# The first four FFN gate tiles from the un-normalized sum, with a moments matrix at the turn

### Which function is being tuned?

```python
mix = mixer_merge(...)                       # ends with m @ w_o, width 1024
xp = layer_norm(ALPHA * xp + mix, ln1_g, ln1_b)
a, g = jnp.split(xp @ w_ffn_in, 2, axis=-1)  # 2 x 2816 columns
acc = conv_b + sum(conv_w[j] * ap[:, j:j + t] for j in range(3))   # ap: earlier rows, then a
h = jax.nn.gelu(acc) * g
xp = layer_norm(ALPHA * xp + h @ w_ffn_out, ln2_g, ln2_b)
```

### What does the change do?

The gate of the first four tiles (parts 0 to 3) is multiplied from the un-normalized sum times the gain. Two columns, gain and bias, are appended to the sum's 67. The result has 69 rows; its turn becomes a product with a 69 by 67 matrix (reciprocal deviation on the diagonal, minus mean and deviation below, times the same) that normalizes while it turns. For this both halves of the sum are copied out of PSUM by ScalarE, turned by TensorE, and split in high part and remainder. Parts 0 and 1 move ahead of the normalized sum's turns, parts 2 and 3 stay behind the second `ffn_in`. The statistics and the normalization read the copies. The ten products are gone.

```diff
 def gate_parts(f):
     if f < 4:
-        return [2 * f, 2 * f + 1]
+        return [2 * f, 2 * f + 1] if f else []
...
-FFN_SLABS = []
+FFN_SLABS = [gate_slab(0)]
...
# ScalarE
-            for p in gate_parts(0):
-                gate_high(p)
+            def sum_kept(j):
+
+                act.wait_ge(pe_done, after(pe_done, f"mixer summed {j}"))
+                A.activation(TG[j][0:NO, 0, :], bank(6 + j, D // 2, 0, NO), ACT.Copy).then_inc(act_done, at(act_done, f"sum kept {j}"))
+
+            def gained_high(j):
+                act.wait_ge(dve_done, after(dve_done, f"gained {j}"))
+                A.activation(SGX[:, 0, 4 * j:4 * j + 4, 0:NO], GAINED[j][:], ACT.Copy).then_inc(act_done, at(act_done, f"gained high {j}"))
+
+            A.activation(MOM_L[0:NO, 0:NO], IDENT[0:NO, 0:NO], ACT.Copy)
+            A.activation(SGX[:, 0, :, NO:], gain_and_bias, ACT.Copy).then_inc(act_done, at(act_done, "gain and bias high"))
+            gate_high(0)
+            sum_kept(0)
+            gate_high(1)
+            gained_high(0)
+            sum_kept(1)
...
+            gained_high(1)
             x2_high(0)
             x2_high(1)
...
+                if f == 0:
+                    act.wait_ge(pe_done, after(pe_done, "moments turned"))
+                    A.activation(MOM[0:NO + 2, :], bank(7, NO, 0, NO + 2), ACT.Copy).then_inc(act_done, at(act_done, "moments kept"))
                 for p in gate_parts(f + 1):
                     gate_high(p)
# VectorE
-            for j in range(2):
-                dve.wait_ge(pe_done, after(pe_done, f"mixer summed {j}"))
-                V.bn_stats(ST6[0:NO, j, :], bank(6 + j, D // 2, 0, NO)).then_inc(*step())
+            def sum_read(j):
+                dve.wait_ge(act_done, after(act_done, f"sum kept {j}"))
+                V.bn_stats(ST6[0:NO, j, :], TG[j][0:NO, 0, :]).then_inc(*step(f"sum read {j}"))
+
+            def gained(j):
+
+                dve.wait_ge(pe_done, after(pe_done, f"sum turned {j}"))
+                V.tensor_tensor(GAINED[j][:], bank4(2 + j), vec("ln1g")[:, 4 * j:4 * j + 4].unsqueeze(2).to_broadcast([P, 4, NO]), ALU.mult
+                                ).then_inc(*step(f"gained {j}"))
...
+            gate_low(0)
+            sum_read(0)
+            gained(0)
+            gained_low(0)
+            sum_read(1)
             own()
             V.bn_aggr(SM[0:NO, 65:67], ST6[0:NO, :, :].rearrange("p a b -> p (a b)")).then_inc(*step("ln1 stats"))
+            gate_low(1)
             dve.wait_ge(act_done, after(act_done, "ln1 deviation"))
             V.reciprocal(SM[0:NO, 69:70], SM[0:NO, 68:69]).then_inc(*step())
...
-            gate_low(0)
-            for j in range(2):
-                dve.wait_ge(act_done, after(act_done, f"x2 high {j}"))
-                V.tensor_tensor(X2X[:, 1, 4 * j:4 * j + 4, :], X2[:, 4 * j:4 * j + 4, :], X2X[:, 0, 4 * j:4 * j + 4, :].bitcast(F32), ALU.subtract
-                                ).then_inc(*step(f"x2 low {j}"))
-            gate_low(1)
+            gained(1)
+            V.tensor_scalar(MOM_R[0:NO, :], IDENT[0:NO, 0:NO], SM[0:NO, 69:70], None, ALU.mult).then_inc(*step())
+            V.tensor_scalar(MOM_L[0:NO, NO:NO + 1], SM[0:NO, 65:66], -1.0, None, ALU.mult).then_inc(*step())
+            V.tensor_copy(MOM_L[0:NO, NO + 1:NO + 2], SM[0:NO, 68:69]).then_inc(*step("moments"))
+            gained_low(1)
...
                 for p in gate_parts(f + 1):
                     gate_low(p)
+                for j in range(2) if f == 0 else ():
+                    dve.wait_ge(act_done, after(act_done, f"x2 high {j}"))
+                    V.tensor_tensor(X2X[:, 1, 4 * j:4 * j + 4, :], X2[:, 4 * j:4 * j + 4, :], X2X[:, 0, 4 * j:4 * j + 4, :].bitcast(F32), ALU.subtract
+                                    ).then_inc(*step(f"x2 low {j}"))
# TensorE
+            def sum_turn(j):
+                wait(f"a:sum kept {j}")
+                take((2 + j,), f"d:gained {j}")
+                for k in range(4):
+                    i = T.transpose(bank(2 + j, NO, NW * k), TG[j][0:NO, 0, P * k:P * k + P], IDENT[0:NO, 0:NO])
+                done(i, f"sum turned {j}")
...
-            for i in range(28, PARTS):
+            for i in range(28, 31):
                 mix_part(i)
-
-
-            take((0,))
-            for n in range(10):
-                T.matmul(bank(0, D // 2, 0, NO), MIXH[:, 0, :], XOX[:].rearrange("p a k c -> p (a k c)")[:, 0:D // 2], start=True, stop=True)
+            sum_turn(0)
+            mix_part(31)
+            gate_part(0)
+            sum_turn(1)
+            gate_part(1)
...
             def gate_turn(g):
                 wait(f"a:gate of tokens kept {g}")
+                if g == 0:
+                    wait("a:moments kept")
...
-                    i = T.transpose(bank(2 + g % 2, NO, NW * j), GTOK[g % 2][0:NO, P * j:P * j + P], IDENT[0:NO, 0:NO])
+                    to, of = bank(2 + g % 2, NO, NW * j), GTOK[g % 2][0:NO if g else NO + 2, P * j:P * j + P]
+                    i = T.transpose(to, of, IDENT[0:NO, 0:NO]) if g else T.matmul(to, of, MOM[0:NO + 2, :], start=True, stop=True)
...
             for f in range(FT):
                 ffn_in(f)
+                if f == 0:
+                    wait("d:moments")
+                    take((7,), "a:moments kept")
+                    done(T.matmul(bank(7, NO, 0, NO + 2), MOM_L[0:NO, :], MOM_R[0:NO, :], start=True, stop=True), "moments turned")
```

More of the change, by code:

```diff
@@ L284, in build @@
         KVG = put([P, KVL])
+        r_ukv = top[0]
         UKV = put([P, 2, 1024])
+        X2X = at_offset(r_ukv, [P, 2, KT, NO], F32R)
+        (SUM0, SUM1, MOM_L, MOM_R, MOM, end) = over(r_ukv + 2 * KT * NO * 4, [P, 4, NO], [P, 4, NO], [P, NO + 2], [P, NO], [P, NO])
+        GAINED = (SUM0, SUM1)
+        assert end <= top[0]
         IDX = put([P, 8], I32)
@@ L316, in build @@
         RQS, RQT = put([P, RH, NO]), put([P, RH, NO])
-        top[0] = r_xo + 2 * KT * NO * 4
+        top[0] = r_xo + 2 * KT * (NO + 2) * 4
         XOX = at_offset(r_xo, [P, 2, KT, NO], F32R)
-        X2X = at_offset(r_xo, [P, 2, KT, NO], F32R)
+        SGX = at_offset(r_xo, [P, 2, KT, NO + 2], F32R)
         assert r_q - 384 + 3 * D * 4 <= r_xo
@@ L541, in rope_parts @@
             return out
+        gain_and_bias = VEC[:, VOFF["ln1g"][0]:VOFF["ln1g"][0] + 2 * KT].rearrange("p (a k) -> p k a", a=2)
         def block_of(f, j):
@@ L955, in _ @@
             act.wait_ge(dve_done, after(dve_done, "ln1 shift"))
-            A.activation(TG1[0:NO, 1, :], bank(7, D // 2, 0, NO), ACT.Identity, scale=SM[0:NO, 69:70], bias=SM[0:NO, 70:71]
+            A.activation(TG1[0:NO, 1, :], TG1[0:NO, 0, :], ACT.Identity, scale=SM[0:NO, 69:70], bias=SM[0:NO, 70:71]
                          ).then_inc(act_done, at(act_done, "ln1 normed 1"))
@@ L974, in gate_tokens @@
                     act.wait_ge(pe_done, after(pe_done, f"gate turned {g - 2}"))
-                A.activation(GTOK[g % 2][0:NO, 0:n], bank(6 + g % 2, n, 0, NO), ACT.Copy).then_inc(act_done, at(act_done, f"gate of tokens kept {g}"))
+                rows = NO if g else NO + 2
+                A.activation(GTOK[g % 2][0:rows, 0:n], bank(6 + g % 2, n, 0, rows), ACT.Copy).then_inc(act_done, at(act_done, f"gate of tokens kept {g}"))
+            gained_high(1)
             x2_high(0)
@@ L1368, in gate_low, with gained_low @@
                                 ).then_inc(*step(f"gate low {p}"))
-            for j in range(2):
-                dve.wait_ge(pe_done, after(pe_done, f"mixer summed {j}"))
-                V.bn_stats(ST6[0:NO, j, :], bank(6 + j, D // 2, 0, NO)).then_inc(*step())
+            def sum_read(j):
[5 more added lines that the diff above has]
+                                ).then_inc(*step(f"gained {j}"))
+            def gained_low(j):
+                dve.wait_ge(act_done, after(act_done, f"gained high {j}"))
+                V.tensor_tensor(SGX[:, 1, 4 * j:4 * j + 4, 0:NO], GAINED[j][:], SGX[:, 0, 4 * j:4 * j + 4, 0:NO].bitcast(F32), ALU.subtract
+                                ).then_inc(*step(f"gained low {j}"))
+            dve.wait_ge(act_done, after(act_done, "gain and bias high"))
+            V.tensor_tensor(SGX[:, 1, :, NO:], gain_and_bias, SGX[:, 0, :, NO:].bitcast(F32), ALU.subtract).then_inc(*step())
+            gate_low(0)
[3 more added lines that the diff above has]
+            sum_read(1)
             own()
             V.bn_aggr(SM[0:NO, 65:67], ST6[0:NO, :, :].rearrange("p a b -> p (a b)")).then_inc(*step("ln1 stats"))
+            gate_low(1)
             dve.wait_ge(act_done, after(act_done, "ln1 deviation"))
@@ L1378, in _ @@
             V.scalar_tensor_tensor(SM[0:NO, 70:71], SM[0:NO, 65:66], -1.0, SM[0:NO, 69:70], ALU.mult, ALU.mult).then_inc(*step("ln1 shift"))
-            V.tensor_scalar(TG0[0:NO, 1, :], bank(6, D // 2, 0, NO), SM[0:NO, 65:66], SM[0:NO, 69:70], ALU.subtract, ALU.mult
+            V.tensor_scalar(TG0[0:NO, 1, :], TG0[0:NO, 0, :], SM[0:NO, 65:66], SM[0:NO, 69:70], ALU.subtract, ALU.mult
```

(40 more changed lines are left out.)

### Where does the old version spend its time?

The page is one execution under the profiler, slowest core; times in us unless marked ns, Lnnn a source line. Parts: engine busy times, 40 slices in busy tenths (PEclk is TensorE's granted clock), DMA queues, the critical chain, the costliest instruction groups (busy, mean ns, idle before and its releaser), DMA issues.

```text
span 346.1 us, 5611 instructions; the slowest of 8 cores (344.4 to 346.1 us)
## 1 busy us (share of the span) xinstructions
PE 321.2 (93%) x2178; PEld 254.7 (74%) x2178; DVE 220.4 (64%) x434; ACT 174.6 (50%) x324; POOL 6.7 (2%) x17
## 2 busy tenths in 40 slices
PE   0599999999999999998999999999999999999992
PEld 0497886799999878765766866657787777778870
DVE  1899662448324386843673467888958777777675
ACT  1565444543213475654146167479745666556560
POOL 0000000000401100000000000000000000000000
PEclk9999999999999999999999999999999999999997
DMA  7999200696296624433185999999968999999001
GB/s 174 326 347 325 110 3 0 203 293 235 90 275 210 241 100 140 153 121 124 32 294 190 266 320 335 329 340 299 362 249 266 335 333 348 329 342 350 9 1 37
DMA packets 12231, 76.49 MB, mean 221 GB/s; under 512 B 1794, under 2 KB 2434, under 8 KB 3629
## 3 DMA queue, kind: packets, MB, share of 16 engines
q1 hardware_dynamic: 11191, 71.08, 61.3%
q0 software_dynamic: 720, 4.72, 4.3%
q10 hardware_dynamic: 294, 0.33, 0.5%
HBM read 75.34 MB, written 0.79 MB: 220 GB/s over the span
## 4 chain that ended last, share of the span: by engine, by line
PE 87%; DVE 8%; DMA 2%; ACT 1%; issue 1%; DVEq 0%; ACTq 0%
PE PS L1507 14%; PE PS L1951 11%; PE PS L1995 8%; PE PS L1595 7%; PE PS L1772 4%; PE PS L1776 4%; PE PS L1773 4%; PE PS L1971 3%; PE PS L1747 3%; PE PS L1976 3%; PE PS L1967 3%; PE PS L1734 3%; PE PS L1688 2%; PE PS L1523 2%; DMA sb<-x_rows 2%; PE PS L1860 2%
## 5 line engine op out<-in xcount | busy, mean ns | idle before, releaser
L1507 PE MATMUL PS<-sb,sb 128*128 128x266 f32 (+3 forms) x312 | 48.5, 314 | 0.6 <-DVE sb L1073 0.6
L1507 PEld LDWEIGHTS PS<-sb,sb 128*128 128x128 f32 x312 | 43.8, 189 | 5.0 <-issue 1.9
L1951 PEld LDWEIGHTS PS<-sb,sb 128*128 128x128 f32 x352 | 42.6, 192 | 3.3 <-issue 0.4
L1951 PE MATMUL PS<-sb,sb 128*128 128x112 f32 (+1 forms) x352 | 42.6, 274 | 0.3 <-ACT sb L960 0.3
L1217 DVE TENSOR_TENSOR sb<-sb,sb 128x1024 fp32r<-128x1024 f32 x32 | 38.2, 1216 | 3.3 <-ACT sb L827 3.0
L1419 DVE TENSOR_TENSOR sb<-sb,sb 128x1024 fp32r<-128x1024 f32 x22 | 26.9, 1224 | 16.5 <-ACT sb L985 16.4
L985 ACT ACTIVATE sb<-sb 128x1024 fp32r<-128x1024 f32 x22 | 23.2, 1056 | 25.7 <-PE PS L1995 25.7
L827 ACT ACTIVATE sb<-sb 128x1024 fp32r<-128x1024 f32 x32 | 33.0, 1052 | 5.7 <-DMA sb<-w_all 3.6
L1995 PE MATMUL PS<-sb,sb 128*67 128x512 f32 x132 | 34.3, 396 | 0.5 <-DVE sb L1412 0.5
L1367 DVE TENSOR_TENSOR sb<-sb,sb 128x1024 fp32r<-128x1024 f32 x22 | 26.6, 1222 | 4.6 <-ACT sb L949 4.6
L1995 PEld LDWEIGHTS PS<-sb,sb 128*67 128x67 f32 x132 | 17.8, 137 | 11.8 <-DVE sb L1412 1.0
(11 more groups left out here) (253 smaller groups left out, 482.7 us busy)
## 6 DMA issues: line engine op xcount, KB each, us to landing
sb<-w_all SPq DMA_DIRECT2D x50, 1024.0 KB, 12.9
sb<-w_own SPq DMA_DIRECT2D x10, 1024.0 KB, 14.3
sb<-x_rows SPq DMA_DIRECT2D x4, 512.0 KB, 10.6
sb<-consts SPq DMA_DIRECT2D x1, 1959.0 KB, 26.8
sb<-w_c SPq DMA_DIRECT2D x1, 1152.0 KB, 11.8
sb<-w_ukv SPq DMA_DIRECT2D x1, 1024.0 KB, 28.4
sb<-state SPq DMA_DIRECT2D x1, 256.0 KB, 5.7
state_s_out<-sb SPq DMA_DIRECT2D x1, 256.0 KB, 5.9
```

Source lines behind the costliest of these rows:

```text
L1507: i = T.matmul(out, x, w, start=k == 0 and n == 0, stop=k == KT - 1 and n == 2)
L1951: i = T.matmul(bank(f % 2, n), block_of(f, k), X2W[:, NO * k:NO * k + n], start=nth == 0, stop=nth == KT - 1)
```

### What were the times without the change?

| | us |
|---|---|
| median of 3 runs | 347.75 |
| the profiled execution | 347.94 |
| its span on the slowest core | 346.1 |
| TensorE products, busy | 321.2 (93%) |
| VectorE, busy | 220.4 (64%) |
| ScalarE, busy | 174.6 (50%) |

### What happened to the run time?

New time over old: 1.0118, so slower.

The changed kernel takes 352.4 us (median of 4 runs, 351.78 to 352.9) against 347.84 us before, 4.6 us or 1.0131 times by these medians. The ratio of the executions on record is 1.0118, 95% interval 1.0094 to 1.0142; 1.0118 times the time of before would be 4.1 us more. The profiled execution took 352.90 us, with a span of 351.1 us on its slowest core (before 347.94 and 346.1). Times and ratios leave out two executions of the experiments, of 382 and 384 us, in which one die ran at a clearly lower clock than the other.

What follows compares the result with a forecast made beforehand. TensorE was taken to set the pace while ScalarE and VectorE deliver converted gate tiles on time. A normalized sum 2.7 us later plus net 0.5 made 3.2 us more; forecast 350.7 us, range 348.0 to 352.0.

Steps and rivals of the forecast that it cites:

- The ten repeated products only end when the sum can be turned: Before the normalized sum's turn: the products take 2.48 us; without them alone that turn would still begin at 234.03.
- What can be gained is 1.6 us of TensorE work: TensorE work around the change: 2.48 us removed, less eight more turns (0.71) and about 0.2 for the moments.
- New waits delay the normalized sum by 2.7 us: Ahead of the normalized sum's turn: ScalarE's sum copies and a 1.21 us gate remainder move it to about 236.75.
- From that turn the third FFN product follows in 9.85 us instead of 10.42: After that turn: two gate tiles less, but TensorE waits about 1.4 us for a conversion and 0.9 for the remainder.
- ScalarE's copy of the gate lands 1.0 us too late for the gate's turn: After the third FFN product: the copy, formerly at 244.65, delays the gate's turn by 1.0 us.
- Afterwards TensorE alone counts, so nothing returns: Behind the changed stretch: work is TensorE's alone, so none of the 3.2 us lost is regained.
- The faster side, 346.2 us: Engines overlap better and waits hide behind gate products, so the 1.6 us come through; chance of faster 0.12.

### Why the prediction had the direction and undershot the size

The measured cause first. The change makes the kernel 4.1 (by the ratio) to 4.6 us (by the medians) slower because the normalized sum, on which all 22 FFN steps hang, is turned 2.4 us later; because the gate's turn as a product costs 0.7 us more; and because the idle TensorE time that the change opens lets the granted clock fall on some cores, some 1.25 us each. With the normalization put first, the gate turned by plain transposes (which leaves out its normalization) and the idle time filled with products that nobody reads, the kernel takes 1.0004 times the time of before (0.999 to 1.0019).

The prediction said 350.7 us, 3 us more than before, and a range of 348.0 to 352.0; its own terms add up to 3.2, which would be 350.95. The measured median of 352.4 is slower, as forecast, and 0.4 us above the range; the ratio of 1.0118, which has an interval of 1.0094 to 1.0142, would give 351.9, just inside it. The stretch named below runs, on each core, from the second turn of the mix (four transposes among the mixer's products, before the change 11.2 us ahead of the normalized sum's turn) to the fourth FFN product. Point by point:

- *The ten repeated products only end when the sum can be turned, so taking them out alone leaves that turn where it is.* The turn did stay: with nothing but these products taken out it came 11.2 us after the mix turn, as before. But that is where the sum failed: it took them to be worth nothing else, and had no term for the clock. Without them TensorE stood idle for 2.46 us, the clock fell to its lower level on all eight cores, the stretch around it grew from 27.8 to 30.4 to 30.8 us, and the kernel took 351.66 us, 1.0068 times before. The changed kernel's own idle time did this on three cores of eight: 32.0 to 32.1 us there, 30.8 on the five others. With products in two of its waits no core fell in the traced execution. The Trainium skill ("TensorE: Matmul & The Clock Gate", Part 1) has a gate between 1.2 and 2.4 GHz that is set by how busy TensorE has been recently; the granted 0.50 behind these waits agrees with it. The busy time in the profile does not account for every fall, though: on two cores of the changed kernel the clock fell ahead of the change while TensorE was busy for 20.00 of 20 us.
- *What can be gained is 1.6 us of TensorE work.* Too much: the eight turns of the sum, priced at 0.71, took 0.49 to the products behind them (0.27 and 0.22), and the moments, priced at 0.2, took 0.8 (0.12 for the matrix, 0.69 more in the gate's turn). That leaves 1.2 us of the 2.48, and none of it came through.
- *New waits delay the normalized sum by 2.7 us.* Right in mechanism, 2.4 in size (6.87 against 4.48 us from the same mixer products). The sum's copy by ScalarE and its turn ahead of the last mixer part, the second copy, and the gate remainder of 1.17 us ahead of the reciprocal were all in the trace. With the normalization moved ahead and the same work kept, the stretch fell from 30.8 to 28.6 us on the two cores that kept their clock: order, not the amount of work, is what cost.
- *From that turn the third FFN product follows in 9.85 us instead of 10.42.* Measured 10.08: the two gate parts moved ahead (some 2.8 us of TensorE) brought only 0.34, since TensorE waited 0.93 for the next conversion and 1.20 for its remainder, forecast as 1.4 and 0.9.
- *ScalarE's copy of the gate lands 1.0 us too late for the gate's turn.* This term was mis-assigned. The copy is done at 250.11 and the turn begins at 250.17, some 0.25 after the FFN product's work is through. The larger part is the turn itself: four products with the moments matrix took 0.91 us, four transposes 0.22 before and 0.27 when put back, and the stretch then fell by 0.7. That the two parts make 0.95, near the 1.0 of the forecast, is luck.
- *Afterwards TensorE alone counts, so nothing returns.* It held: from the fourth FFN product to the end 95.5 us before, 95.8 after. Most of the 0.3 (0.23) lies behind the last FFN product; its cause stays open.
- *The faster side, 346.2 us, if the waits hide behind the gate products.* They did not.

At full clock the terms are 2.37, less 0.34, plus 0.95: 3.0 us, near the forecast 3.2, as errors of single terms cancel. What is missing to the 4.6 of the medians, 1.6, is put down to the clock in the stretch where it fell, to 0.3 behind the stretch, and to the spread of the slowest core; only the first two are shown by the traces, 1.25 and 0.3. The last is only partly settled: the slowest core of the profiled execution had lost 1.6 us to a fall of the clock ahead of the change, in code that both kernels share. The trace of the kernel before shows no such fall; its other executions have cores with a mean clock of 0.992, the same as the two cores with that fall in the kernel with all three costs undone, so it seems to meet both kernels, but no trace of before shows it. That filling the waits saves time as a whole is likewise not shown: its ratio of 1.0104 has an interval up to 1.0143.

### What carries over to other kernels?

Products whose result nobody reads can hold the clock; before counting their time as free, ask what idle time their removal leaves and what runs behind it. Work that fills a wait must not stand in front of the chain that ends that wait, on any engine: here two copies, a turn and a gate remainder, put ahead of the normalization, made it 2.4 us late, as much as the 2.5 us of the gap they were to use. Price a transpose that becomes a product by its own rows (here 0.22 us became 0.91).

### What did the runs show of the hardware that was not expected?

- Idle time split in two (0.93 and 1.20 us with 0.5 us of products between) lowered the clock on three of eight cores, 2.46 us in one piece on all eight, 1.58 us followed by 1.3 us of turns on six. The same program on the same chip keeps or loses it core by core.
- The clock also fell without idle time in the profile: right behind eight products of one column each, with TensorE busy for 20.00 of 20 us around it, on one to three cores in each trace but that of the kernel before. It cost 1.6 us each time (29.9 to 30.0 us to the mix turn, 28.3 to 28.4 without it).
- Four transposes of 67 rows are four TensorE instructions and take 0.22 us; four products of the 69 by 128 gate copies with a 69 by 67 matrix are listed as eight and take 0.91.
